# Eight cores, a two-block transformer: three small unread matmuls ahead of each of twelve weight blocks late in the program

### What is the reference?

```python
def swa_sink_attention(x, pos, k_sh, v_sh, w_q, b_q, sinks, w_o, b_o):
    ...
    out = jnp.einsum('bnkgqs,bnskd->bnqkgd', probs.astype(x.dtype), vb).reshape(B, S, D_MODEL)
    return out @ w_o + b_o

def squared_relu_mlp(x, w_up, w_down):
    return jnp.square(jax.nn.relu(x @ w_up)) @ w_down

def second_block(...):
    ...
    for i in range(DEPTH_2):
        ...
        x = layer_norm(DEEPNORM_ALPHA * x + mix, mix_ln_g[i], mix_ln_b[i])
        x = layer_norm(DEEPNORM_ALPHA * x + squared_relu_mlp(x, mlp_w_up[i], mlp_w_down[i]), mlp_ln_g[i], mlp_ln_b[i])
        x = x + jax.nn.sigmoid(x @ ple_w_gate[i] + ple_b_gate[i]) * (p[i] @ ple_w_proj[i])
    return x
```

### What does the change do?

Ahead of each of the first six blocks of `out3` and of `up10`, after the wait for the block's tokens and before the wait for its weights, TensorE does three matmuls of 128x192 in bf16 into PSUM bank 6, which nobody reads. That makes 36 matmuls in all.

```diff
+            def spaced(k):
+
+                if k < 6:
+                    keep_warm(6, 3)
+
...
                     def ready(k, q=q):
                         if q == 0:
                             normed_ready(2)(k)
+                            spaced(k)
                         elif k == 2:
                             turn_hidden_own(1, q - 1)
                     own_blocks(f"up1{q}", whole(f"up1{q}"), own_tokens, ready)
...
-                own_blocks("out3", whole("out3"), lambda k: MT[:, k, :], lambda k: pe.wait_ge(mt_ready, k // 4 + 1), opened=True)
+
+                def mixed_ready(k):
+
+                    pe.wait_ge(mt_ready, k // 4 + 1)
+                    spaced(k)
+
+                own_blocks("out3", whole("out3"), lambda k: MT[:, k, :], mixed_ready, opened=True)
```

### What does the profiler show before the change?

One profiled execution on the slowest core, in us unless ns is written; L12 is line 12 of the kernel. 1 busy time (PEld: TensorE's weight loads), 2 busy tenths in 40 slices (PEclk: granted clock), 3 DMA queues, 4 the chain that ended last, 5 costly groups with the idle time before them and its releaser, 6 DMA issues.

```text
span 737.6 us, 9632 instructions; the slowest of 8 cores (731.3 to 737.6 us)
## 1 busy us (share of the span) xinstructions
PE 717.8 (97%) x3790; PEld 499.0 (68%) x3790; DVE 369.2 (50%) x521; ACT 303.3 (41%) x570; POOL 223.9 (30%) x182
## 2 busy tenths in 40 slices
PE   6999999999999999999999999999999999999995
PEld 4888888867778787878897566666666655743333
DVE  4374879056485415660046588666655856421012
ACT  4122434166389303332132476665555574401001
POOL 3886566630144465897343000000000000000000
PEclk7999999999999999999999999999999999999998
DMA  8533222310010126236445586665466489999992
GB/s 238 184 115 115 87 85 86 116 60 1 30 58 29 65 85 228 87 115 214 157 172 172 166 313 229 230 227 208 163 237 230 178 296 293 324 337 343 340 332 99
DMA packets 23540, 129.86 MB, mean 176 GB/s; under 512 B 3060, under 2 KB 4296, under 8 KB 11592
## 3 DMA queue, kind: packets, MB, share of 16 engines
q1 hardware_dynamic: 22464, 127.00, 50.7%
q10 hardware_dynamic: 1032, 2.25, 1.2%
HBM read 128.90 MB, written 0.26 MB: 175 GB/s over the span
## 4 chain that ended last, share of the span: by engine, by line
PE 83%; DMA 7%; ACT 4%; DVE 3%; POOL 1%; issue 0%; ACTq 0%; SPq 0%; POOLq 0%; DVEq 0%
PE PS L1361 16%; PE PS L1346 14%; PE PS L898 5%; PE PS L899 5%; PE PS L900 5%; DMA RING_OWN<-in_wide_weights 5%; PE PS L938 3%; PE PS L940 3%; PE PS L939 3%; PE PS L1032 2%; PE PS L895 2%; PE PS L1030 2%; PE PS L1031 2%; PE PS L1082 1%; DMA X<-in_x 1%; PE PS L1067 1%
## 5 line engine op out<-in xcount | busy, mean ns | idle before, releaser
L789 POOL TENSOR_TENSOR W_lo<-W_raw,W_hi 128x1024 fp32r<-128x1024 f32 x53 | 134.2, 2532 | 4.4
L898 PE MATMUL PS<-A,W_hi 128*128 128x512 f32 x184 | 72.0, 391 | 0.4 <-POOL W_lo L789 0.3
L899 PE MATMUL PS<-A,W_lo 128*128 128x512 f32 x184 | 71.6, 389 | 0.0
L900 PE MATMUL PS<-A,W_hi 128*128 128x512 f32 x184 | 71.6, 389 | 0.0
L786 POOL TENSOR_TENSOR HOLD<-HOLD 1x1 f32<-1x1 f32 x57 | 15.2, 267 | 157.5 <-PE PS L1153 63.5
L2751 DVE TENSOR_TENSOR WB_lo<-RING_OWN,WB_hi 128x1024 fp32r<-128x1024 f32 x41 | 49.4, 1222 | 16.4 <-ACT WB_hi L2060 14.5
L787 POOL TENSOR_SCALAR W_hi<-W_raw 128x1024 fp32r<-128x1024 f32 x53 | 55.4, 1045 | 0.0
L2060 ACT ACTIVATE WB_hi<-RING_OWN 128x1024 fp32r<-128x1024 f32 x41 | 42.8, 1043 | 0.0
L898 PEld LDWEIGHTS PS<-A,W_hi 128*128 128x128 f32 x184 | 34.5, 188 | 9.3 <-issue 1.5
L1793 ACT ACTIVATE HOLD_ACT<-HOLD_ACT 1x1 f32<-1x1 f32 x88 | 17.5, 199 | 54.5 <-PE PS L1346 42.3
L900 PEld LDWEIGHTS PS<-A,W_hi 128*128 128x128 f32 x184 | 34.5, 188 | 7.3
(11 more groups left out here) (476 smaller groups left out, 1555.3 us busy)
## 6 DMA issues: line engine op xcount, KB each, us to landing
RING_OWN<-in_wide_weights SPq DMA_DIRECT2D x37, 1024.0 KB, 7.2
W_raw<-in_weights SPq DMA_DIRECT2D x53, 512.0 KB, 3.4
RING_LATE<-in_wide_weights SPq DMA_DIRECT2D x18, 1024.0 KB, 6.9
RING_LAST<-in_wide_weights SPq DMA_DIRECT2D x10, 1024.0 KB, 22.3
W_raw<-in_wide_weights SPq DMA_DIRECT2D x7, 1024.0 KB, 8.6
X<-in_wide_weights SPq DMA_DIRECT2D x6, 1024.0 KB, 7.4
MIXED<-in_wide_weights SPq DMA_DIRECT2D x6, 1024.0 KB, 10.3
RING_MORE<-in_wide_weights SPq DMA_DIRECT2D x6, 1024.0 KB, 17.0
```

Source lines behind the costliest of these rows:

```text
L789: pool.tensor_tensor(W_lo[:, s, :], raw, W_hi[:, s, :].bitcast(F32), ALU.subtract).then_inc(w_lo, 1)
L898: pe.matmul(PS[:, bank, :], W_hi[:, slot, w], hi[:, kk, :], start=first, stop=False)
L899: pe.matmul(PS[:, bank, :], W_lo[:, slot, w], hi[:, kk, :], start=False, stop=False)
L900: done = pe.matmul(PS[:, bank, :], W_hi[:, slot, w], lo[:, kk, :], start=False, stop=last)
```

### What were the times without the change?

| what | before |
|---|---|
| median of the timed runs | 738.45 us (737.91 to 738.99) |
| profiled execution | 739.42 us; span of its slowest core (1) 737.6 us |
| spans of the cores 0 to 7 | 731.3, 737.6, 733.9, 731.3, 732.5, 734.1, 735.9, 734.8 us |
| TensorE busy, core 1 | 717.8 us (97%) |
| core 1, out product and up10 | 645.7 to 652.8 us, 657.0 to 665.8 us; no wait for DMA in them |
| core 1, last weight transfer | issued at 692.22 us, landed 33.74 us later |
| transfers after 600 us, median from issue to landing | RING_LATE 11.7 us, RING_OWN 15.7, RING_LAST 22.3, RING_MORE 26.6 |
| TensorE's waits for DMA after 600 us | core 1: 1.4 + 1.4 us; cores 4, 6, 7: 0.6 or 0.7 + 1.3 or 1.4; cores 2 and 5: 1.3, 1.4; core 0: 1.2; core 3: 0.9 |

### What was expected?

TensorE was taken to bound the stretch with the added matmuls, the last weights' landing the end; 3.3 us added, mostly absorbed by waits, and a kept clock ended core 1 1.2 us earlier: 737.3 us off 738.45, range 735.5 to 739.7.

### Faster or slower?

The kernel needs nearly the same time, 0.47% more.

The kernel with the change takes 740.47 us (median of 11 runs, 739.72 to 741.72) beside 737.41 us before (10 runs): 1.0047 times as long, 95% interval 1.0035 to 1.0058. It is slower by some 3 us, which is less than half a per cent, and lies outside the forecast range. Two executions with the groups ahead of the out product alone and one with six matmuls a group, in which the cores of one die ran at a lower clock and the kernel took 761 to 806 us, are left out of all that follows.

A forecast was written before the change was run, and what follows sets the result against it.

The forecast's parts named there:

- that term: TensorE's path before the gate product: 36 matmuls at 0.09 us add about 3.3 us, perhaps 0.5 less or more for changing kinds.
- The slack: Gate product, core 1: last weights still land at 726.0 us, so 2.8 us of TensorE's waits take most of the delay.
- The rival: Weight queue: freed slots pace it, last weights land later, nothing is absorbed, 741.8 us; chance of slower 0.01.
- The clock: Core 1 after its waits: with them filled it keeps its clock, needing 10.1 us from last block to end, not 11.5.
- A gain of 1.2 us: Core 1's end: gate product starts at 723.6 us, reaches its last-landing block at 726.35, ends at 736.45, 1.2 us earlier.

### Why was the prediction wrong?

**The main cause: an unread matmul over the whole array costs far more between matmuls that use half of it than in a run of its own kind.** The change, three such matmuls ahead of each of twelve weight blocks, put 5.8 us onto TensorE's path (from the attention to the gate product 74.67 us before, 80.45 us after, the same on all eight cores), 5.78 / 12 = 0.48 us for each group of three. Only half of that is the matmuls: with six in a group the path is 83.42 us, so 36 more cost 2.97 us, 0.083 us each and 0.25 us for three. The other 0.48 - 0.25 = 0.23 us come with each break in the stream of weight blocks. The starting times show where. Before, two blocks of core 1 take 1.77 us, 0.88 us each:

```profile
645.71 1.94 PE L1361 MATMUL PS<-RING_MORE,MT 128*64 128x512 f32 x8
647.48 1.89 PE L1361 MATMUL PS<-MIXED,MT 128*64 128x512 f32 x8
```

With the change the group of three takes 0.35 us to the block behind it (645.49 to 645.84 us), 0.10 more than its 0.25, and a block with another group behind it takes 1.01 or 1.02 us (645.84 to 646.85 us), 0.14 more than 0.88.

**The step that failed was that term.** The forecast took the price of one from a run of twenty, 1.82 us / 20 = 0.09 us, times 36 = 3.3 us, and allowed half a microsecond either way for changing between the kinds. The price was right for a run; the breaks were allowed 0.5 us and cost some 12 x 0.23 = 2.8 us. With the same 36 matmuls in two runs of 18, the path grew by 3.21 us only and the kernel took 737.7 us, 1.0005 times the kernel before (0.9990 to 1.0019). So number, kind and stage were the same, and the spacing alone made the difference between nothing measurable and 3 us.

**What the break costs is a matter of width.** With the unread matmuls over 64 of the array's columns each, in turns in the lower and the upper half, as the weight blocks' own two are, the path grew by 1.93 us only, so a group of three cost 1.93 / 12 = 0.16 us and not 0.48. They were still bf16 and 192 columns long, so neither type nor length makes the 0.48 us. As 0.16 is also less than the 0.25 us of three in a full-width run, the unread matmuls ran beside others themselves; how much of the gain is that and how much the break was not separated. Both speak for this mechanism: the blocks' two matmuls run side by side in the two halves; a full-width one has to let both finish, and the next block has to fill both again. The Trainium skill, "TensorE: Matmul & The Clock Gate", Part 3, says that small matmuls addressed to different tiles of the array run at the same time. The trace agrees: before, the rows of a block start in pairs, 0.01 us apart within a pair and 0.43 us from pair to pair, each row 0.59 us long; and with the half-width unread matmuls a block's first matmul starts between the unread ones. That width decides is shown; that it is the waiting for both halves, and not something else of a full-width weight load, was not taken apart further.

**The slack was there and was taken.** The forecast said that the last weights would land no later, and that the waits for them in the gate product would swallow the delay. With the change no core waits for DMA there. On core 1 the last transfer was issued 4.0 us later (696.21 for 692.22 us) and landed no later: at 722.7 us, 26.5 us after its issue, where before it was 726.0 us. In the median of the eight cores it landed at 723.3 us before, at 722.6 us with the change and at 722.9 us with six matmuls a group. The rival, in which slots freed later also delay the last weights and all added work is paid, is refuted by these landings, and by the same 36 matmuls in two runs: 3.2 us of work for a ratio of 1.0005.

**The clock came back, as forecast.** Before, core 1 was granted 0.72 of full speed in the microsecond in which it sat idle, and 0.50, the 1.2 GHz level, for the two microseconds behind the second wait:

```profile
724.00:725.00 1.00, 0.70 (x8) 0.20 (x3) 0.00 (x0) 0.00 (x0) 0.00 (x0) 1.00 0.08 33
725.00:726.00 1.00, 0.00 (x0) 0.00 (x0) 0.00 (x0) 0.00 (x0) 0.00 (x0) 0.72 0.02 8
726.00:728.00 2.00, 1.90 (x10) 1.28 (x12) 0.00 (x0) 0.00 (x0) 0.00 (x0) 0.50 0.00 0
```

(windows of core 1 before; the columns are the stretch, its length, the busy time of each engine, the granted clock, the DMA share and GB/s). With the change it is 1.00 on every core until 731 us. Core 1's time from the start of the gate product to the end shrank from 17.8 to 13.1 us: 2.75 us of waits, about 1.5 us of slow clock (11.5 us from the last block's arrival to the end before, 727.14 to 737.1 = 10.0 us now), and some 0.4 us around the waits that were not taken apart.

**The sum, with the right term.** The path grows by 5.8 us; the tail, from the start of the gate product to a core's end, shrinks by 2.2 us in the median of the cores (15.4 to 13.2 us), and up to 4.7 us on the core that waited most. What is left is +3.6 us on a typical core, beside 3.1 us in the medians (interval of the ratio: 2.6 to 4.3 us). In the time of the slowest core the slack comes out at 2 to 3 us: an added 2.88 us (the groups ahead of the out product alone) gave a ratio of 1.0004 (0.9986 to 1.0022), 3.21 us gave 1.0005, 5.78 us gave 1.0047, and 8.75 us (six matmuls a group) gave 1.0071 (1.0046 to 1.0096).

The mean of the eight cores' spans says it more closely. Over all executions it is 733.1 us before, and 733.9, 734.2, 737.0 and 739.5 us with these four additions: of 2.88, 3.21, 5.78 and 8.75 us, 0.8, 1.1, 3.9 and 6.4 were paid. So an average core absorbs about 2 us, and what goes beyond is paid. The slowest core hides about 1 us more: it stood 2.6 us over the mean before and 1.5 to 1.8 us over it with any of the additions. In the traces the core that waited most, core 1, got back 4.7 us from the gate product on, and core 3, which waited least, 1.0 us.

**The forecast also leaned on one execution.** Its core 1 began this stretch at 645.1 us and waited 2.75 us for weights; the other cores began between 642.1 and 644.3 us and had 0.9 to 2.0 us of waits. That execution took 739.42 us, longer than any of the ten timed runs before (735.5 to 739.0 us). A gain of 1.2 us reckoned on the core that waited most in it did not hold for the median run: with the 36 matmuls in two runs, where the added work was about what had been reckoned, no gain is seen (1.0005, 0.9990 to 1.0019, where 737.3 on 738.45 is 0.9984). So this step failed too. That this kernel took 737.7 us, near the 737.3 us of the forecast, is luck: the forecast counted from 738.45 us, the median of two runs, and over ten runs the kernel before takes 737.41 us.

### What carries over to other kernels?

Price filler work by what it does to the stream in which it is put, not by its pace in a run of its own: subtract the start-to-start distance of the neighbours with and without it, and count the breaks apart from the instructions. Where the neighbours use half of the array side by side, put the filler in one run at the edge of the stream, or give it the neighbours' width. And when a wait for data is to absorb a delay, take the wait of the core that waits least as well as that of the one that ends last. Here an average core absorbed about 2 us where the core that ended last had waits of 2.75 us, and what went beyond was paid.

### What did the runs show of the hardware that was not expected?

- A break in a stream of half-array matmuls by full-width ones cost 0.23 us beyond the matmuls' own 0.083 us each; three half-width ones cost 0.16 us in all.
- The two runs of 18 cost 3.21 us, 0.24 us over the 2.97 us of 36 matmuls, so about half of 0.23 us a break. They stand at the edges of the stream, with no block ahead of them to be drawn out from 0.88 to 1.02 us: the first 18 take 1.59 us, 0.10 us over 18 x 0.083, and the blocks behind them 0.88 us as before.
- Waits of only 1.35 and 1.40 us, 1.1 us of work between them, were followed by a granted clock of 0.50 on core 1 before, and waits of 0.67 and 1.34 or 1.37 us on cores 6 and 7 too. On core 4 waits of 0.59 and 1.39 us were not, nor a single wait of 0.9 to 1.4 us on cores 0, 2, 3 and 5: there the clock stayed full in the gate product.
